# A hybrid layer on eight cores: the own-row products from w_b to w_down turned from plain float32 into three passes over rounded pairs, with six weight slots

## The chip, the cores and the metric

The kernel runs on the 8 cores of one Trainium2 chip, all at the same time and with no exchange between them. The time of a run is the device time of the slowest core, in microseconds.

## The reference

One inference step of a hybrid layer (D = 1024) for a prompt of 1024 rows and 8 decode requests of 16 rows. What matters here is its second half, in which every row stands for itself:

```python
branch_a = y.astype(x.dtype) @ w_a          # y: the state-space branch, 1024 channels
branch_b = o @ w_b                          # o: the attention branch
merged = sigmoid(gate_a) * branch_a + sigmoid(gate_b) * branch_b
x = x + merged @ w_out
hf = rmsnorm(x, norm_ffn_g)
x = x + (silu(hf @ w_gate) * (hf @ w_up)) @ w_down      # D_FF = 2816
g = sigmoid(rmsnorm(x, norm_ple_g) @ w_ple_gate)
x = x + g * (p @ w_ple)
```

Ahead of it stand one input projection (z, xBC, dt, q, k, v and two gates), a causal convolution, an exact chunked scan with 16 heads, and stick-breaking attention with 16 heads of 64 channels. All inputs are float32.

## The kernel before

**Who does what.** Core c owns 128 prompt rows and one decode request of 16 rows, OWN = 144 rows. The keys, values and scan inputs that its rows need from earlier rows (the prefix, ROWS = 1040) it computes itself. Activations lie transposed: 128 channels on the partitions, KT = 8 tiles of channels, rows along the free side.

**Units and blocks.** All weights come as units: 128 x 2048 numbers (1024 KB: 8 row groups k of 256 output columns), or for w_down 128 x 1408 (704 KB: 11 row groups of 128 columns). `UNITS` lists them in order of use: first B, x, k, v (prefix, "split" units) with C, z, q between them, then ga, gb, wb, wa, wo (4 units each), 11 pairs of gate and up, 16 down units, one emb unit, 4 pg units. A unit has one or more blocks, each a PSUM bank filled in two halves; for an own unit the halves are the two tiles of 128 output channels x 144 rows. Four banks are used in turn. Four down units fill one block.

**Two forms of product.** The split units are turned into pairs of rounded numbers (type float32r): ScalarE copies the raw unit to `w_hi` (`split`), VectorE writes raw - w_hi to `w_lo` (`split_lo`), and `passes` issues three matmuls for each row group: hi x hi, hi x lo, lo x hi, 256 to 384 columns wide. Own units (`one_tile`, `down_part`) are multiplied raw, as plain float32: weights stationary, 144 activation columns moving. The profile shows each plain product as two matmul and two weight load records.

**Slots and queues.** Raw units lie in SLOTS = 3 buffers `w_raw`; unit n + 3 is loaded on SP's queue when unit n has been multiplied (or split). The order of all work is one list, `SCHEDULE`, written out by `schedule()` from rules on slots; each engine goes through it and takes its own events in this order. The attention of the last head group runs beside ga and gb.

**After the attention.** wb: VectorE multiplies the bank by sigmoid(gate_b) into `merged`. wa: VectorE multiplies by sigmoid(gate_a) into `x_gained`, GpSimd adds both (`merge_done`). wo: VectorE adds the bank to `x` and scales it by the norm's weight to `x_gained`, ScalarE squares it, GpSimd adds up, one product with ones gives the statistics after the first gate unit. gate and up: VectorE multiplies the bank by 1/rms, ScalarE applies silu to the gate, GpSimd multiplies both into `ffn_act`. down: the same as wo, for the next norm.

## Time and profile before

| what | us |
|---|---|
| median of 2 runs | 790.86 (790.07 to 791.64) |
| the profiled execution, device time | 789.58 |
| its span on the slowest core (core 3) | 788.1 |
| spans of the eight cores | 780.0 to 788.1 |
| TensorE busy | 744.1 (94%) |
| VectorE busy | 310.8 (39%) |
| ScalarE busy | 188.9 (24%) |
| GpSimd busy | 44.8 (6%) |
| moved by DMA | 104.72 MB, 133 GB/s over the span |

The span goes from the first to the last instruction of a core; the device time of the same execution lies 1.5 us around it. The engines work at the same time, so their shares don't add up. Matmul records overlap each other in the trace (a record is longer than the distance to the next start), so the pace of TensorE is read from starts or counts over a stretch, not from the mean length of a record.

### The profile page before, as it was taken

Reading aid. Unit: us, or ns where it says so; the run is one execution under the profiler, and the core shown is the slowest. Engines: PE = TensorE matmul, PEld = TensorE weight load, DVE = VectorE, ACT = ScalarE, POOL = GpSimd, SP = SyncE. Lnnn points to the kernel's source line nnn. Section 1 sums busy time; section 2 is a strip of 40 time slices with the busy share of each in tenths; the row PEclk is TensorE's granted clock in tenths of the full one; section 3 lists DMA queues with packets and bytes.
Section 4 is the critical chain, followed back from the end, with each engine's and each line's share of the span. In section 5 each row is a group of like instructions: output and inputs, shape, how many; then the busy total and the mean of one; then the engine's idle time right before and its main releaser. Section 6 shows DMA issues by size and latency. Waiting matters only on the chain.

```text
span 788.1 us, 14508 instructions; the slowest of 8 cores (780.0 to 788.1 us)
## 1 busy us (share of the span) xinstructions
PE 744.1 (94%) x5505; PEld 697.5 (89%) x5505; DVE 310.8 (39%) x587; ACT 188.9 (24%) x327; POOL 44.8 (6%) x86
## 2 busy tenths in 40 slices
PE   2989999979999989999999999999999999999896
PEld 2979998869998878789889988988899999999895
DVE  4545857565857542731471074015101211110015
ACT  5645131231141313322332132123100110000013
POOL 0000001010200100000000000000001110100000
PEclk9999999999999999999999999999999999999999
DMA  8771140210340204213013120306477777777781
GB/s 243 263 217 67 55 125 37 81 54 1 100 142 1 67 15 138 108 43 119 16 54 109 54 68 2 108 5 221 150 267 267 263 269 263 275 235 224 238 282 69
DMA packets 21650, 104.72 MB, mean 133 GB/s; under 512 B 2560, under 2 KB 6592, under 8 KB 12624
## 3 DMA queue, kind: packets, MB, share of 16 engines
q1 hardware_dynamic: 21584, 103.80, 39.8%
q8 instruction: 47, 0.77, 0.4%
q14 instruction: 19, 0.16, 0.1%
HBM read 100.92 MB, written 2.87 MB: 132 GB/s over the span
## 4 chain that ended last, share of the span: by engine, by line
PE 81%; DMA 6%; DVE 5%; issue 3%; ACT 2%; SPq 1%; DVEq 0%; POOL 0%; ACTq 0%; POOLq 0%
PE bank L699 34%; PE bank L743 29%; DMA x_by_row<-x_rows 4%; PE bank L787 4%; DMA w_raw<-w_down_units 3%; PE bank L988 2%; PE bank L953 2%; PE bank L1006 2%; PE bank L891 2%; PE bank L1014 1%; PE bank L882 1%; SPq L606 1%; ACT L1242 1%; PE bank L905 1%; PE bank L970 0%
## 5 line engine op out<-in xcount | busy, mean ns | idle before, releaser
L699 PE MATMUL bank<-h_hi,w_hi 128*128 128x384 f32 (+1 forms) x480 | 164.5, 343 | 13.8 <-DVE w_lo L1400 13.8
L699 PE MATMUL bank<-h_lo,w_hi 128*128 128x384 f32 (+1 forms) x480 | 155.4, 324 | 0.0
L699 PE MATMUL bank<-h_hi,w_lo 128*128 128x384 f32 (+1 forms) x480 | 154.9, 323 | 0.0
L699 PEld LDWEIGHTS bank<-h_hi,w_hi 128*128 128x128 f32 x480 | 91.6, 191 | 22.1 <-issue 20.9
L743 PE MATMUL bank<-x_gained,w_raw 128*128 128x144 f32 x832 | 102.7, 286 | 0.0
L743 PEld LDWEIGHTS bank<-x_gained,w_raw 128*128 128x128 f32 x832 | 102.2, 190 | 0.0
L699 PEld LDWEIGHTS bank<-h_lo,w_hi 128*128 128x128 f32 x480 | 91.8, 191 | 0.6
L699 PEld LDWEIGHTS bank<-h_hi,w_lo 128*128 128x128 f32 x480 | 91.4, 190 | 0.0
L699 PE MATMUL bank<-w_hi,h_hi 128*128 128x256 f32 (+3 forms) x288 | 82.3, 286 | 0.0
L699 PE MATMUL bank<-w_lo,h_hi 128*128 128x256 f32 (+3 forms) x288 | 81.6, 283 | 0.0
L699 PE MATMUL bank<-w_hi,h_lo 128*128 128x256 f32 (+3 forms) x288 | 81.0, 281 | 0.0
L743 PE MATMUL bank<-h_own,w_raw 128*128 128x144 f32 (+1 forms) x576 | 80.0, 298 | 0.0
L1622 DVE TENSOR_TENSOR_SCAN left<-keep,left 128x512 f32<-128x512 f32 x32 | 41.0, 1281 | 95.8 <-ACT keep L1260 95.7
L743 PEld LDWEIGHTS bank<-h_own,w_raw 128*128 128x128 f32 x576 | 76.0, 198 | 2.9 <-issue 2.4
L699 PEld LDWEIGHTS bank<-w_lo,h_hi 128*128 128x128 f32 (+1 forms) x288 | 51.8, 180 | 0.8
L699 PEld LDWEIGHTS bank<-w_hi,h_hi 128*128 128x128 f32 (+1 forms) x288 | 51.7, 180 | 0.8
L699 PEld LDWEIGHTS bank<-w_hi,h_lo 128*128 128x128 f32 (+1 forms) x288 | 51.7, 179 | 0.8
L787 PE MATMUL bank<-ffn_act,w_raw 128*128 128x144 f32 x352 | 45.3, 288 | 4.0 <-DMA w_raw<-w_down_units 3.8
L787 PEld LDWEIGHTS bank<-ffn_act,w_raw 128*128 128x128 f32 x352 | 43.7, 190 | 5.5 <-issue 5.4
L1272 ACT ACTIVATE weights_t<-bank 128x512 f32<-128x512 f32 (+1 forms) x36 | 20.7, 574 | 66.8 <-PE bank L988 66.4
L1409 DVE TENSOR_TENSOR w_lo<-w_raw,w_hi 128x2048 fp32r<-128x2048 f32 x13 | 29.7, 2285 | 14.2 <-ACT w_hi L1087 14.2
L1460 DVE SCALAR_TENSOR_TENSOR conv_x<-xbc_raw,vectors_sb,conv_x 128x1043 f32<-128x1043 f32 x24 | 31.2, 1302 | 1.5
(227 smaller groups left out, 806.6 us busy)
## 6 DMA issues: line engine op xcount, KB each, us to landing
w_raw<-w_units SPq DMA_DIRECT2D x70, 1024.0 KB, 5.2
w_raw<-w_down_units SPq DMA_DIRECT2D x16, 704.0 KB, 5.6
x_by_row<-x_rows SPq DMA_DIRECT2D x8, 512.0 KB, 8.3
x_in<-x_t SPq DMA_DIRECT2D x4, 768.0 KB, 12.4
k_cache<-k_cache_t SPq DMA_DIRECT2D x4, 512.0 KB, 3.8
v_cache_sb<-v_cache SPq DMA_DIRECT2D x4, 512.0 KB, 5.1
x_in<-x_t SPq DMA_DIRECT2D x2, 544.0 KB, 14.6
w_raw<-w_units SPq DMA_DIRECT2D x2, 512.0 KB, 10.8
```

Source lines behind the costliest of these rows:

```text
L606: sp.dma_start(S.x_in[rb][:, ks, :], x_rows_of(A["x_t"], rb)[:, ks, :]).then_inc(S.x_in_done[rb][j], 16)
L699: last = pe.matmul(out, lhs, rhs, start=(start and m == 0), stop=(stop and m == len(pairs) - 1))
L743: last = pe.matmul(out, raw_tiles(n)[:, k, t * P:(t + 1) * P], rhs(k), start=(k == 0), stop=(k == KT - 1))
L787: last = pe.matmul(out, w[:, k, :], S.act[:, f, :], start=(f == 0), stop=(f == FT - 1))
L891: pe.matmul(S.st[:, 0:HC], S.b_rows[:, c, :], S.dxe[c % 2][:, :], start=(c == 0), stop=(c == CHUNKS - 2))\
L953: last = pe.matmul(S.zb[i][:, :], q[half, pair, 0:P], k[half, pair, keys_], start=True, stop=(part == 0))
L988: last = pe.transpose(out[:, c * P:c * P + m], w[0:m, c * P:(c + 1) * P], S.tables[0:m, 0:m])
L1006: last = pe.matmul(S.ob[64 * i:64 * i + 64, pair * P:(pair + 1) * P], S.v_rows[:, 4 * part + c, (h + i) * HD:(h + i + 1) * HD], w_t[i][:, ...
L1272: last = act.activation(w_t[:, :, 0:m], S.att_tp[:, :].rearrange("p (c m) -> p c m", c=4)[:, :, 0:m], ACT.Copy)
L1409: dve.tensor_tensor(lo, raw, hi.bitcast(F32), ALU.subtract).then_inc(S.lo_done.sem, 1)
L1460: return dve.scalar_tensor_tensor(out, src[:, t:t + n], w, out, ALU.mult, ALU.add)
L1622: dve.tensor_tensor_scan(rev(left, c0, c0 + w), rev(keep, 0, w), rev(keep, 0, w), left[:, c0 + w:c0 + w + 1], ALU.mult, ALU.bypass).then_i ...
```

## The change

All units of wb, wa, wo, gate, up and down are multiplied as rounded pairs in three passes, as the prefix units are; emb, pg, ga, gb, z, q and C stay plain.

- Weights: ScalarE copies each raw unit to one of three `high` buffers (`own_high`; two of them are the prefix's `w_hi`), VectorE writes raw - high over the raw unit itself, in two halves (`own_low`; `low` is the same memory as `raw` under the rounded type). The slot is free when the unit's products are done.
- Slots: from ga on there are DEEP = 6 slots, the three old ones, two in the memory of `w_lo` (free after the last prefix unit) and a new one.
- Activations: ScalarE writes the high parts of `o`, `y`, `merged`, the gained x and the FFN's product; VectorE the low parts of `o`, `y` and x, GpSimd those of `merged` and the FFN's product.
- TensorE: `split_tile` issues three matmuls of 144 columns for each row group; the first unit of each kind (i = 0) does both tiles up to row group 5 and then both tiles for 6 and 7. `down_part` does the same with 11 row groups.
- Order: `around_own` puts `own_hi` for unit n + 3 ahead of the end of unit n, `own_lo` for unit n + 2 behind it.

The diff, cut to its core:

```diff
@@ -126,6 +131,13 @@
 LAST_IN_TWO = (0, 1, 2, (3, 0), (3, 1))
 UNIT_AT = {(u.kind, u.i): n for n, u in enumerate(UNITS)}
 SPLIT_UNITS = [n for n, u in enumerate(UNITS) if u.split]
+OWN_SPLITS = [n for n, u in enumerate(UNITS) if u.kind in OWN_SPLIT_KINDS]
+DEEP_FROM = UNIT_AT["ga", 0]
+SLOT_OF = [n % SLOTS if n < DEEP_FROM + SLOTS else (n - DEEP_FROM) % DEEP for n in range(len(UNITS))]
+SLOT_OF = [(DEEP_FROM + s) % SLOTS if n >= DEEP_FROM + SLOTS and s < SLOTS else s for n, s in enumerate(SLOT_OF)]
+USED_BEFORE = [max((m for m in range(n) if SLOT_OF[m] == SLOT_OF[n]), default=None) for n in range(len(UNITS))]
+NEXT_LOADS = {n: [m for m in range(n + 1, len(UNITS)) if USED_BEFORE[m] == n] for n in range(len(UNITS))}
+NEXT_LOADS[DEEP_FROM - 1] += [n for n in range(DEEP_FROM, len(UNITS)) if USED_BEFORE[n] is None]
 DOWN_UNITS = [n for n, u in enumerate(UNITS) if u.kind == "down"]
 BLOCKS = [(n, i) for n, u in enumerate(UNITS) for i in range(u.blocks)]
...
@@ -227,7 +239,18 @@
 
     for kind, what in (("gate", "ffn"), ("pg", "ple")):
         put(end(kind), ("stat", what))
-        before.setdefault(BLOCK_AT[UNIT_AT[kind, 0], 0], []).append(("norm", what))
+        first = before.setdefault(BLOCK_AT[UNIT_AT[kind, 0], 0], [])
+        if kind == "gate":
+            first += [("own_lo", UNIT_AT[kind, 0] + 2, h) for h in range(2)]
+        first.append(("norm", what))
+
+
+    first = start("ga")
+    for g in range(NG):
+        put(first + 1 + 2 * g, ("y_hi", g))
+        put(first + 2 + 2 * g, ("y_lo", g))
+        put(first + (4 + 3 * g if g < 3 else NE + 3), ("o_hi", g))
+        put(first + (5 + 3 * g if g < 3 else NE + 4), ("o_lo", g))
 
 
     out = []
...
@@ -255,8 +279,30 @@
             n = ev[1]
         elif ev[0] == "block" and not UNITS[ev[1]].split and ev[2] == UNITS[ev[1]].blocks - 1:
             n = ev[1]
-        if n is not None and n + SLOTS < len(UNITS):
-            out.append(("load", n + SLOTS))
+        if n is not None:
+            out += [("load", m) for m in NEXT_LOADS[n] if m < DEEP_FROM + SLOTS or not UNITS[n].split]
+        if ev[0] == "block" and ev[1:] == (DEEP_FROM - 1, UNITS[DEEP_FROM - 1].blocks - 1):
+            out += [("load", m) for m in NEXT_LOADS[DEEP_FROM - 1] if m >= DEEP_FROM + SLOTS]
+    return out
+
+
+def around_own(events):
+
+    last_wo = UNIT_AT["wo", 3]
+    out = []
+    for ev in events:
+        ends = ev[0] == "part" or ev[0] == "block" and ev[2] == UNITS[ev[1]].blocks - 1
+        n = ev[1] if ends else None
+        hi = [("own_hi", n + HIGHS)] if ends and n + HIGHS in OWN_SPLITS else []
+        lo = [("own_lo", n + 2, h) for h in range(2)] if ends and n + 2 in OWN_SPLITS and n + 2 != last_wo + 3 else []
+        if n == last_wo:
+            out += [ev, lo[0], ("x_lo", 3), lo[1]] + hi
+        else:
+            out += hi + [ev] + lo
+        if ends and UNITS[n].kind == "wo" and n != last_wo:
+            out.append(("x_lo", UNITS[n].i))
+        if ends and UNITS[n].kind == "up":
+            out.append(("act_split", UNITS[n].i))
     return out
 
 
...
-    S.raw = [sb(f"w_raw{n}", [P, UNIT]) for n in range(SLOTS)]
+
+
+    def over(name, shape, again, at=ctx):
+        with ExitStack() as first:
+            v = sb(name, shape, at=first)
+        return v, sb(again, shape, F32R, at)
+
+    S.raw, S.low = [list(v) for v in zip(*[over(f"w_raw{n}", [P, UNIT], f"w_low{n}") for n in range(SLOTS)])]
     S.w_hi = [sb(f"w_hi{n}", [P, KT, UC + n * NH], F32R) for n in range(2)]
+    with ExitStack() as first:
+        S.raw += [sb(f"w_raw{SLOTS + n}", [P, UNIT + n * KT * NH], at=first) for n in range(2)]
     S.w_lo = [sb(f"w_lo{n}", [P, KT, UC + n * NH], F32R) for n in range(2)]
+    flat = lambda t: t[:, :, :].rearrange("p k c -> p (k c)")[:, 0:UNIT]
+    S.low += [flat(t) for t in S.w_lo]
+    S.high = [flat(t) for t in S.w_hi]
     S.h_own = sb("h_own", [P, KT, LEAD + OWN])
     S.v_rows, S.v_s = sb("v_rows", [P, CHUNKS, UC]), sb("v_rows_sample", [TD, UC])
 
-    S.y = sb("y", [P, KT, OWN])
...
@@ -592,14 +669,17 @@
 
 def sync_program(nc, sp, S, A):
     def load(n):
-        if n >= SLOTS:
-            sp.wait_ge(*raw_free(S, n - SLOTS))
-        slot = S.raw[n % SLOTS]
+        if USED_BEFORE[n] is not None:
+            sp.wait_ge(*raw_free(S, USED_BEFORE[n]))
+        elif n >= SLOTS:
+
+            sp.wait_ge(*unit_done(S, DEEP_FROM - 1))
+        slot = S.raw[SLOT_OF[n]]
         if UNITS[n].kind == "down":
-            sp.dma_start(slot[:, 0:DOWN], A["w_down_units"][DOWN_UNITS.index(n)]).then_inc(S.raw_in[n % SLOTS], 16)
+            sp.dma_start(slot[:, 0:DOWN], A["w_down_units"][DOWN_UNITS.index(n)]).then_inc(S.raw_in[SLOT_OF[n]], 16)
         else:
             m = n if n < DOWN_UNITS[0] else n - len(DOWN_UNITS)
-            sp.dma_start(slot[:, :], A["w_units"][m]).then_inc(S.raw_in[n % SLOTS], 16)
+            sp.dma_start(slot[:, 0:UNIT], A["w_units"][m]).then_inc(S.raw_in[SLOT_OF[n]], 16)
 
     def x_rows(rb, j):
         ks = slice(PIECES[rb][j][0], PIECES[rb][j][-1] + 1)
...
@@ -743,39 +823,69 @@
             last = pe.matmul(out, raw_tiles(n)[:, k, t * P:(t + 1) * P], rhs(k), start=(k == 0), stop=(k == KT - 1))
         return last
 
+    def split_tile(n, t, x_hi, x_lo, ks=range(KT), ready=None):
+
+        out = acc_of(S, n, 0)[:, t * OWN:(t + 1) * OWN]
+        hi = S.high[OWN_SPLITS.index(n) % HIGHS][:, :].rearrange("p (k c) -> p k c", k=KT)
+        lo = S.low[SLOT_OF[n]][:, 0:UNIT].rearrange("p (k c) -> p k c", k=KT)
+        cols = slice(t * P, (t + 1) * P)
+        for k in ks:
+            if k % 4 == 0 or k == ks[0]:
+                pe.wait_ge(*S.own_lo_done.at((n, k // 4)))
+            if ready and k % 2 == 0:
+                pe.wait_ge(*ready(k // 2))
+            for m, (w, x) in enumerate(((hi, x_hi), (hi, x_lo), (lo, x_hi))):
+                last = pe.matmul(out, w[:, k, cols], x(k), start=(t == 0 and k == 0 and m == 0), stop=(k == KT - 1 and m == 2),
+                                 skip_group_check=True)
+        return last
+
+    def split_product(n, part, x_hi, x_lo, ready=None):
+
+        if UNITS[n].i:
+            return split_tile(n, part, x_hi, x_lo, ready=ready)
+        for t in range(2):
+            last = split_tile(n, t, x_hi, x_lo, (range(6), range(6, KT))[part], ready)
+        return last
+
     def own_product(n, i, t):
         u = UNITS[n]
+        if u.kind == "wb":
+            for j in range(4):
+                pe.wait_ge(*S.o_lo_done.at(j))
+            return split_product(n, t, lambda k: S.o_hi[:, k, :], lambda k: S.o_lo[:, k, :])
+        if u.kind == "wa":
+            for j in range(4):
+                pe.wait_ge(*S.y_lo_done.at(j))
+            return split_product(n, t, lambda k: S.y_hi[:, k, :], lambda k: S.y_lo[:, k, :])
+        if u.kind == "wo":
+            return split_product(n, t, lambda k: S.m_hi[:, k, :], lambda k: S.m_lo[:, k, :],
+                                 S.merged_lo.at)
+        if u.kind in ("gate", "up"):
+            return split_product(n, t, lambda k: S.xg_hi[:, k, :], lambda k: S.xg_lo[:, k, :],
+                                 lambda i: S.xg_done.at(("ffn", i)))
+        if u.kind == "down":
+            return down_part(n) if t else None
         pe.wait_ge(*raw_arrived(S, n))
         if u.kind == "C":
             pe.wait_ge(*S.h_own_done.all())
             return one_tile(n, t, lambda k: S.h_own[:, k, :], LEAD + OWN)
         if u.kind in ("z", "q", "ga", "gb"):
             return one_tile(n, t, lambda k: S.h_own[:, k, LEAD:])
-        if u.kind == "wb":
-            pe.wait_ge(*S.o_done.at(3))
-            return one_tile(n, t, lambda k: S.o[:, k, :])
-        if u.kind == "wa":
-            return one_tile(n, t, lambda k: S.y[:, k, :])
-        if u.kind == "wo":
-            return one_tile(n, t, lambda k: S.merged[:, k, :], ready=S.merge_done.at)
-        if u.kind in ("gate", "up"):
-            return one_tile(n, t, lambda k: S.xg[:, k, :], ready=lambda i: S.xg_done.at(("ffn", i)))
         if u.kind == "pg":
             return one_tile(n, t, lambda k: S.xg[:, k, :], ready=lambda i: S.xg_done.at(("ple", i)))
         if u.kind == "emb":
             pe.wait_ge(S.own_in, 32)
-            w = S.raw[n % SLOTS][:, :].rearrange("p (k c) -> p k c", k=PLE // P)
+            w = S.raw[SLOT_OF[n]][:, 0:UNIT].rearrange("p (k c) -> p k c", k=PLE // P)
             cols = slice((2 * i + t) * P, (2 * i + t + 1) * P)
             return passes(acc_of(S, n, i)[:, t * OWN:(t + 1) * OWN],
                           [(w[:, k, cols], S.p_t[:, k, :]) for k in range(PLE // P)])
-        return down_part(n) if t else None
 
     def down_part(n):
 
         q = UNITS[n].i % 4
         block = n - q + 3
-        w = S.raw[n % SLOTS][:, 0:DOWN].rearrange("p (k c) -> p k c", c=P)
-        pe.wait_ge(*raw_arrived(S, n))
+        hi = S.high[OWN_SPLITS.index(n) % HIGHS][:, 0:DOWN].rearrange("p (k c) -> p k c", c=P)
+        lo = S.low[SLOT_OF[n]][:, 0:DOWN].rearrange("p (k c) -> p k c", c=P)
         if q == 0:
             pe.wait_ge(*bank_free(block, 0))
         half = FT // 2
...
@@ -784,7 +894,10 @@
             f = (q % 2) * half + k
             if UNITS[n].i < 2:
                 pe.wait_ge(*S.act_done.at(f // 2))
-            last = pe.matmul(out, w[:, k, :], S.act[:, f, :], start=(f == 0), stop=(f == FT - 1))
+            if k * P in DOWN_HALVES:
+                pe.wait_ge(*S.own_lo_done.at((n, DOWN_HALVES.index(k * P))))
+            for m, (w, x) in enumerate(((hi, S.act_hi), (hi, S.act_lo), (lo, S.act_hi))):
+                last = pe.matmul(out, w[:, k, :], x[:, f, :], start=(f == 0 and m == 0), stop=(f == FT - 1 and m == 2))
         return last
 
     def bank_free(n, i):
...
@@ -1148,6 +1261,34 @@
     def read_sigmoid(n, out, i):
         act.wait_ge(*S.done.at((n, 0)))
         act.activation(out[:, 2 * i:2 * i + 2, :], own_block(n), ACT.Sigmoid).then_inc(S.read_a.sem, 1)
+
+    def own_high(n):
+
+        m = n - HIGHS
+        act.wait_ge(*raw_arrived(S, n))
+        act.wait_ge(*unit_done(S, m if m in OWN_SPLITS else DEEP_FROM - 1))
+        size = DOWN if UNITS[n].kind == "down" else UNIT
+        act.activation(S.high[OWN_SPLITS.index(n) % HIGHS][:, 0:size], S.raw[SLOT_OF[n]][:, 0:size], ACT.Copy)\
+           .then_inc(S.own_hi_done.sem, 1)
+
+    def high_of(out, src, ready, done):
+        def step(i):
+            act.wait_ge(*ready(i))
+            act.activation(out[:, 2 * i:2 * i + 2, :], src[:, 2 * i:2 * i + 2, :], ACT.Copy).then_inc(done.sem, 1)
+        return step
+
+    y_high = high_of(S.y_hi, S.y, S.y_done.at, S.y_hi_done)
+    o_high = high_of(S.o_hi, S.o, S.o_done.at, S.o_hi_done)
+    merged_high = high_of(S.m_hi, S.merged, S.merge_done.at, S.merged_hi)
+
+    def x_high(i):
+        for k in (2 * i, 2 * i + 1):
+            ins = act.activation(S.xg_hi[:, k, :], S.x[:, k, :], ACT.Copy, scale=S.vec[:, VEC["ffn"]][:, k:k + 1])
+        ins.then_inc(S.x_hi_done.sem, 1)
+
+    def act_high(m):
+        act.wait_ge(*S.act_made.at(m))
+        act.activation(S.act_hi[:, 2 * m:2 * m + 2, :], S.gs[m % 2][:, :, :], ACT.Copy).then_inc(S.act_hi_done.sem, 1)
 
     def squares(what, i, ready):
 
...
@@ -1639,6 +1784,29 @@
 
     def two(t, i):
         return t[:, 2 * i:2 * i + 2, :]
+
+    def own_low(n, h):
+
+        dve.wait_ge(*S.own_hi_done.at(n))
+        cols = (slice(0, DOWN_HALVES[1]), slice(DOWN_HALVES[1], DOWN))[h] if UNITS[n].kind == "down" else slice(h * HALF, (h + 1) * HALF)
+        dve.tensor_tensor(S.low[SLOT_OF[n]][:, cols], S.raw[SLOT_OF[n]][:, cols], S.high[OWN_SPLITS.index(n) % HIGHS][:, cols].bitcast(F32), ALU.subtract)\
+           .then_inc(S.own_lo_done.sem, 1)
+
+    def low_of(out, v, hi, ready, done):
+        def step(i):
+            dve.wait_ge(*ready.at(i))
+            dve.tensor_tensor(two(out, i), two(v, i), two(hi, i).bitcast(F32), ALU.subtract).then_inc(done.sem, 1)
+        return step
+
+    y_low = low_of(S.y_lo, S.y, S.y_hi, S.y_hi_done, S.y_lo_done)
+    o_low = low_of(S.o_lo, S.o, S.o_hi, S.o_hi_done, S.o_lo_done)
+
+    def x_low(i):
+        dve.wait_ge(*S.x_hi_done.at(i))
+        for k in (2 * i, 2 * i + 1):
+            ins = dve.scalar_tensor_tensor(S.xg_lo[:, k, :], S.x[:, k, :], S.vec[:, VEC["ffn"]][:, k:k + 1],
+                                           S.xg_hi[:, k, :].bitcast(F32), ALU.mult, ALU.subtract)
+        ins.then_inc(S.xg_done.sem, 1)
 
     def norm(what):
         j = ("ffn", "ple", "final").index(what)
...
@@ -1810,12 +1979,21 @@
             add_up("ffn" if kind == "wo" else "ple", m if kind == "wo" else m // 4)
         if kind == "wa":
             pool.wait_ge(*S.read_v.at((n, 0)))
-            pool.tensor_tensor(S.merged[:, pair, :], S.merged[:, pair, :], S.xg[:, pair, :], ALU.add).then_inc(S.merge_done.sem, 1)
+            v = S.merged[:, pair, :]
+            pool.tensor_tensor(v, v, S.xg[:, pair, :], ALU.add).then_inc(S.merge_done.sem, 1)
+            pool.wait_ge(*S.merged_hi.at(m))
+            pool.tensor_tensor(S.m_lo[:, pair, :], v, S.m_hi[:, pair, :].bitcast(F32), ALU.subtract).then_inc(S.merged_lo.sem, 1)
         elif kind == "up":
             g = S.gs[m % 2][:, :, :]
             pool.wait_ge(*S.gate_sig.at(m))
             pool.wait_ge(*S.read_v.at((n, 0)))
-            pool.tensor_tensor(S.act[:, pair, :], g, S.us[m % 2][:, :, :], ALU.mult).then_inc(S.act_done.sem, 1)
+            pool.tensor_tensor(g, g, S.us[m % 2][:, :, :], ALU.mult).then_inc(S.act_made.sem, 1)
+
+    def act_low(m):
+        pool.wait_ge(*S.act_hi_done.at(m))
+        pair = slice(2 * m, 2 * m + 2)
+        pool.tensor_tensor(S.act_lo[:, pair, :], S.gs[m % 2][:, :, :], S.act_hi[:, pair, :].bitcast(F32), ALU.subtract)\
+            .then_inc(S.act_done.sem, 1)
 
     pool.memset(S.eps[:, :], EPS)
     pool.memset(S.ones[:, :], 1.0).then_inc(S.setup.sem, 1)
```

## Rows read from the trace of the kernel before

**Rows 1.** Busy time of each engine by stretch; (x) counts instructions, PEclk is the granted clock.
```profile
core 3: us, PE busy (x) PEld busy (x) DVE busy (x) ACT busy (x) POOL busy (x), PEclk, DMA share, GB/s
523.23:574.46 51.23, 51.23 (x409) 44.73 (x408) 18.53 (x23) 13.71 (x28) 0.00 (x0) 0.97 0.48 162
574.46:621.99 47.53, 47.28 (x387) 47.10 (x386) 6.54 (x17) 1.74 (x4) 5.60 (x9) 1.00 0.77 264
621.99:708.55 86.56, 86.56 (x708) 86.53 (x707) 11.62 (x25) 8.26 (x15) 9.00 (x12) 1.00 0.76 262
708.55:757.94 49.39, 45.32 (x354) 43.58 (x353) 3.33 (x11) 1.33 (x3) 3.25 (x6) 1.00 0.74 230
```

**Rows 2.** Chain that ended last: start, us, what.
```profile
626.40 82.32 PE bank L743 x672
...
716.88 6.61 DMA w_raw<-w_down_units
```

**Rows 3.** Timeline of TensorE: start, us, engine, line, what, count; w_b, then w_a.
```profile
574.46 15.84 PE L743 MATMUL bank<-o,w_raw 128*128 128x144 f32 x128
...
590.14 15.84 PE L743 MATMUL bank<-y,w_raw 128*128 128x144 f32 x128
```

**Rows 4.** Waits from 520 us on: total us, times, longest.
```profile
PE bank L787 <- DMA w_raw<-w_down_units: 3.8, 5, 1.6
```

**Rows 5.** Timeline at the end of w_a.
```profile
606.16 0.46 DVE L1705 TENSOR_TENSOR x_gained<-bank,sig_a 128x288 f32<-128x288 f32 x1 [3.46 <-PE bank L743]
606.76 0.79 POOL L1813 TENSOR_TENSOR merged<-merged,x_gained 128x288 f32<-128x288 f32 x1 [3.13 <-DVE x_gained L1705]
```

**Rows 6.** Rounded products by width: 256 and 384 columns (timeline), 272 columns (busy by stretch).
```profile
359.78 0.28 PE L699 MATMUL bank<-w_hi,h_lo 128*128 128x256 f32 x1
...
363.88 0.28 PE L699 MATMUL bank<-w_lo,h_hi 128*128 128x256 f32 x1
...
379.74 0.34 PE L699 MATMUL bank<-h_lo,w_hi 128*128 128x384 f32 x1
...
381.50 0.34 PE L699 MATMUL bank<-h_hi,w_lo 128*128 128x384 f32 x1
...
52.00:72.00 20.00, 20.00 (x160) 1.00 0.34 116
```

**Rows 7.** Timeline of loads and matmuls for the cached values, 32 moving columns.
```profile
353.33 0.97 PEld L1014 LDWEIGHTS bank<-weights_t,v_cache_sb 128*128 128x128 f32 x8
...
353.33 1.08 PE L1014 MATMUL bank<-weights_t,v_cache_sb 128*128 128x32 f32 x8
```

**Rows 8.** Groups of weight loads by form: busy us, mean ns of one.
```profile
L743 PEld LDWEIGHTS bank<-x_gained,w_raw 128*128 128x128 f32 x832 | 102.2, 190 | 0.0
L699 PEld LDWEIGHTS bank<-h_hi,w_lo 128*128 128x128 f32 x480 | 91.4, 190 | 0.0
...
L1006 PEld LDWEIGHTS bank<-weights_t,v_rows 128*64 128x64 f32 x256 | 13.6, 136 | 3.0 <-issue 1.5
...
L699 PEld LDWEIGHTS bank<-w_lo,h_hi 128*16 128x16 f32 x32 | 3.0, 94 | 0.8
...
L959 PEld LDWEIGHTS bank<-masks_bf,ident_bf 128*128 128x128 bf16 x16 | 0.9, 97 | 6.1 <-issue 6.1
```

**Rows 9.** Groups of ScalarE and of VectorE by form: busy us, mean ns.
```profile
L1087 ACT ACTIVATE w_hi<-w_raw 128x2048 fp32r<-128x2048 f32 x13 | 24.8, 1910 | 11.1 <-DMA w_raw<-w_units 7.3 <-PE bank L699 3.8
...
L1157 ACT ACTIVATE x_sq<-x 128x288 f32<-128x288 f32 x11 | 4.9, 442 | 99.4 <-DVE x L1708 97.6 <-DVE x L1665 1.8
...
L1400 DVE TENSOR_TENSOR w_lo<-w_raw,w_hi 128x1024 fp32r<-128x1024 f32 x2 | 2.5, 1226 | 1.0 <-ACT w_hi L1076 1.0
```

**Rows 10.** Timeline of the last attention steps.
```profile
562.30 0.39 ACT L1272 ACTIVATE weights_t<-bank 128x256 f32<-128x256 f32 x1
...
564.24 0.40 PE L1012 MATMUL bank<-weights_t,v_rows_sample 16*128 16x32 f32 x2
```

**Rows 11.** Busy time in a stretch of 256-column products after a change of clock.
```profile
497.67:498.31 0.64, 0.64 (x4) 0.64 (x4) 0.00 (x0) 0.53 (x3) 0.00 (x0) 0.50 0.91 326
```

More of the change, by code:

```diff
@@ L69 @@
 SLOTS = 3
+DEEP = 6
+HALF = UNIT // 2
+DOWN_HALVES = (0, 6 * P)
+HIGHS = 3
+OWN_SPLIT_KINDS = ("wb", "wa", "wo", "gate", "up", "down")
 FIRST_BLOCKS = 6
@@ L247, in schedule @@
         seq.append(ev)
+    seq = around_own(seq)
     out = []
@@ L444, in allocate @@
     with ExitStack() as here:
+        S.act_hi, S.act_lo = [sb(n, [P, FT, OWN], F32R, here) for n in ("ffn_act_hi", "ffn_act_lo")]
+        S.gs, S.us = [[sb(f"{n}{m}", [P, 2, OWN], at=here) for m in range(2)] for n in ("gate_s", "up_s")]
+        S.emb = sb("embedding", [P, KT, OWN], at=here)
+    with ExitStack() as here:
         def att(name, shape, dt=F32):
@@ L460, in allocate @@
     S.w0_in = [sem(f"first_unit_in{j}") for j in range(len(PIECES[0]))]
-    S.raw_in = [sem(f"raw_in{n}") for n in range(SLOTS)]
+    S.raw_in = [sem(f"raw_in{n}") for n in range(DEEP)]
     S.vec_in, S.const_in, S.dt_in = sem("vectors_in"), sem("const_in"), sem("w_dt_in")
@@ L516, in raw_arrived, with unit_done @@
 def raw_arrived(S, n):
-    return S.raw_in[n % SLOTS], 16 * (n // SLOTS + (n % SLOTS != 0))
+    return S.raw_in[SLOT_OF[n]], 16 * sum(SLOT_OF[m] == SLOT_OF[n] for m in range(1, n + 1))
+def unit_done(S, n):
+    return S.done.at((n, UNITS[n].blocks - 1)) if UNITS[n].blocks else S.part_done.at(n)
 def first_part(j):
@@ L541, in raw_free @@
         return split_done(S, SPLIT_UNITS.index(n))
[L542 to L544 removed]
+    return unit_done(S, n)
 def block_read(S, b):
@@ L1709, in block @@
             dve.wait_ge(*read.at((n, i)))
-            gained("ffn" if kind == "wo" else "ple", q)
+            if kind == "down":
+                gained("ple", q)
         elif kind in ("gate", "up"):
```

42 lines of the change are left out of this document (28 added, 14 removed).

## The prediction

> **What bounds the kernel now.** I read the stage table first [rows 1]. The changed products lie in three of its stretches, from 574.46 to 757.94 us: 47.53 + 86.56 + 49.39 = 183.5 us of the 788.1 us span. TensorE is busy for all of them except about 4.3 us, while VectorE is busy for 21.5 us, ScalarE for 11.3 and GpSimd for 17.9. The chain of waits [rows 2] agrees: it runs through TensorE, except for three pieces of 6 to 8 us put down to the `w_down` transfers, the first of which stands in the rows. So in this stretch the time is set by how fast TensorE starts matmuls, and the question is what a product costs in each form.
>
> A plain product here is two matmul records. The product of w_b is 4 units x 2 tiles x 8 row groups = 64 products and has 128 records. They take from 574.46 to 590.14 us, when w_a starts [rows 3], so a record takes 15.68 / 128 = 122.5 ns and a product 245 ns. The changed stages hold 64 (w_b) + 64 (w_a) + 64 (w_out) + 352 (gate and up: 22 units x 16) + 176 (down: 16 x 11) = 720 products. 720 x 245 ns = 176.4 us; one statistics product adds 0.25 us. The remaining 183.5 - 176.7 = 6.8 us is waiting: 6.3 in the down stage (49.39 - 352 x 0.1225 = 6.27), where TensorE waited for w_down five times, 3.8 us in all, with the restart of its sequencer beside it [rows 4], and the rest at the start of w_out, where GpSimd's last merge comes late [rows 5]. Gate and up wait for nothing: (704 + 2) x 0.1225 = 86.5 us.
>
> **Part 1: TensorE's new instructions.** Each product becomes three matmuls on rounded numbers: high weights with high and with low activations, then low weights with high activations. That is 720 x 3 = 2160 matmuls, each with its own load of 128 x 128 stationary numbers, and each only 144 columns wide. The prefix stage already uses this form, but never under 256 columns. There the pace goes by columns alone [rows 6]: 256 wide, 35 starts from 359.78 to 363.88 us give 117 ns; 272 wide, 160 matmuls in 20 us give 125 ns; 384 wide, 10 starts from 379.74 to 381.50 give 176 ns. That is 0.458 ns a column in all three, with nothing fixed on top. Extended to 144 columns it would be 66 ns, three passes 198 ns, and the change would be a gain.
>
> But the line can't be extended that far, because under it lies another limit: loading the stationary side. The rows that show it are the cached values [rows 7]. They have 128 x 128 stationary numbers and only 32 moving columns, two records to a product as every plain float32 product. Eight loads take 0.97 us with the last one 0.19 long, so they start 0.78 / 7 = 111 ns apart; the matmuls (1.08 us, the last 0.28 as those of [rows 6]) start 114 ns apart. Streaming isn't what limits them: at w_b's 122.5 ns for 144 columns, 32 would take 27 ns. Is a load of rounded numbers as slow? The groups of loads [rows 8] say yes: 187 to 191 ns long for 128 columns of `w_hi`, `w_lo` or `h_hi`, 190 for a float32 one; 94 for 16 columns of rounded numbers; 136 for 64 plain ones. Plain and rounded lie on one line of (190 - 94) / 112 = 0.86 ns a column, or 110 ns for 128 columns. At 256 columns of moving data this hides behind 117 ns of streaming, at 144 it doesn't hide behind 66. So a matmul of the new form costs the load: I take 113 ns, between 111 and 114, which is the nearest row with a narrow moving side. The low bound is 107, a nanosecond under what the slope between the loads of 64 and of 128 columns gives (54 / 64 x 128 = 108); the high one 122.5, the pace at which 144 columns with these loads have been seen to run.
>
> **Sum of part 1.** 2160 x 113 ns = 244.1 us, against 176.4. Bounds: 231.1 and 264.6.
>
> The Trainium skill has a rule that would give the other answer: "TensorE: Matmul & The Clock Gate", section "Weight-path perf modes", says that a fast weight load is used by itself for 128 weights of a type that isn't FP32. The trace has one such group, the bf16 identity, at 97 ns a load; the rounded loads at 187 to 191 ns don't show it. What that would give here is the first rival.
>
> **Part 2: what else the TensorE stream meets.** Waiting for w_down goes away. A down unit is 704 KB; it now comes every 11 x 0.245 = 2.7 us, which asks for 267 GB/s where the stretches ran at 262 to 264 [rows 1]. At 11 x 3 x 0.113 = 3.7 us it asks for 193 GB/s, and six slots in place of three start transfers earlier: -6.3 us. A gate or up unit (1024 KB) now comes every 3.92 us and will come every 5.4. The wait at w_out: first unit's part 0 takes both tiles up to the sixth row group, 12 x 3 x 0.113 = 4.1 us, before the last pair is needed. What is late next is the chain behind w_a's last block: ScalarE first has a queued `own_high` (1.91, which waits for the same block), then the copy of merged (0.44), then GpSimd's subtraction (0.79), with semaphores some 3.5 us [rows 5, 9]. Covered by 0.6 us; were the cover gone it would show as the difference. At gate 0 the chain is: residual add 0.46, half an `own_low` 1.23, two `x_low` of 144 columns, under 0.4 each since 288 columns take 0.46: 2.5 us, under the same 4.1. Down unit 0 and 1 need the last pair of `act` only after 3.7 + 3.1 = 6.8 us; the chain (multiply by 1/rms 0.46, product 0.79, `own_high` 1.91 queued ahead, copy 0.44, subtraction 0.79) takes about 4 us. All three cost nothing as long as a product takes over 0.3 us.
>
> **Part 3: the weight splitting.** 34 units of 1024 KB get a ScalarE copy of 1.91 us and a VectorE subtraction in two halves of 1.23 us; 16 down units about 0.7 of that [rows 9]. Per gate or up unit: ScalarE 1.91 + some 0.9 of its other work, VectorE 2.45 + 0.46, against 5.4 us of TensorE; per down unit 1.35 and 1.7 against 3.7. The copy for a unit waits for the product three units back and so starts two units ahead of need; the subtraction comes one unit ahead. What is queued behind `own_high` on ScalarE are silu and the squares, behind `own_low` on VectorE the reading of the next accumulator; with four banks in turn TensorE isn't held by these. Cost nothing. On SP, the loads of the three further units are put ahead of the transfers of x and p, which are wanted only at w_out: nothing.
>
> **Part 4: beside the last attention group (523 to 574 us).** Here VectorE gets eight subtractions of 288 columns (0.46 each) and ScalarE eight copies (0.44), plus the first `own_high` and `own_low`. TensorE is never idle there now [rows 1], but the chain of scores, scan and turned weights is tight: `own_high` for the first w_b unit (1.91 us) is queued just ahead of the copy of the turned weights that now runs from 562.30 to 562.69 and for which the values at 564.24 wait [rows 10]. 562.69 + 1.91 = 564.6, so 0.4 us or a little more. For the rest I allow 1 us, bounds 0 to 4: in all +1.5. The tail after 757.94 us holds no changed instruction and stays.
>
> **Sum.** 244.1 (new) + 0.25 (statistics) - 183.5 (old, with its waits) + 1.5 = +62.3 us. The profiled execution took 789.58 us around its span of 788.1; the median of the runs is 790.86, 1.3 above it, so the median should become 853. With the bounds (183.2 is 183.5 less the statistics): 231.1 - 183.2 + 0 = +47.9, 838.8; 264.6 - 183.2 + 4 = +85, 876, and 2 to 4 us more where the covers of part 2 fail. Own range 838 to 880. A change of 2% (15.8 us) is about what these measurements can tell from none.
>
> **The rivals.**
> (a) The load of rounded numbers isn't the limit, and a matmul costs 66 ns. For: the straight line through three widths, and no row in which rounded loads are seen at their limit. Against: the equal lengths of plain and rounded loads, and 111 ns where loads are the limit. TensorE would need 142.6 us, but the transfers then decide. The three stretches moved 12.5 + 22.7 + 11.4 = 46.6 MB; at 267 GB/s that is 174.5 us, less 11.8 for three more units that lie in the slots when w_b starts: 163 us, -20.5, with 1.5 of waiting 772 us. It decides below 183.2 / 2160 = 85 ns a matmul; between 78 and 85 the time stays within 2%. The fast weight load of the Trainium skill is this case.
> (b) The load isn't hidden behind the matmul before it: 111 + 66 = 177 ns a matmul, 382 us, about 991 us. For it speaks nothing in the prefix; against it that a plain 144-column record starts every 122.5 ns [rows 3], where a load of 111 and a stream that can't be much shorter than the 122.5 would add to over 200. The Trainium skill, "TensorE: Matmul & The Clock Gate", section "The mechanism", says that loads overlap matmuls in flight only where the row group differs; by that the sum would be this one, and the 122.5 ns contradict it.
> (c) Under 256 columns the rounded form has no speed of its own, and each pass costs what a plain product does, 245 ns. No row has a narrower one, so the upper end is open by the trace: 2160 x 0.245 = 529 us, about 1138 us. Against it: the three widths show no growing overhead.
> (d) The waits of part 2 and 3 join up, so that splitting a unit (1.91 + 2.45 + semaphores, 4.6 us) sets the pace. At 5.4 us a unit it can't; it would decide only in (a), and lies in the range otherwise.
>
> **How the numbers follow.** The forecast 0.81; (a) 0.11, of which 0.02 ends within 2%; (b) 0.03; (c) 0.05. The range of the forecast alone leaves out 0.19, so it is the range: 838 to 880. Faster by over 2%: 0.09; within: 0.02; slower: 0.89.
>
> **What the changed profile would show.** Matmuls on `w_high` and `w_low` tiles starting 111 to 115 ns apart; loads still 187 to 190 ns long, back to back; w_b to down 240 to 250 us; idle for w_down gone; a DMA rate near 190 GB/s through gate, up and down; everything to 523 us unchanged. Starts 66 to 85 ns apart would make the prediction wrong, as would a new wait on `own_low` at each unit, or a granted clock at its lower level (1.2 GHz) over long stretches: at that level the 256-column matmuls start 213 ns apart, three in 0.64 us [rows 11].

## The result and the profile after

| | before | changed |
|---|---|---|
| median | 789.74 us (10 runs, 786.29 to 792.94) | 866.11 us (11 runs, 847.26 to 927.84) |
| ratio to before | | 1.0743, interval 1.0714 to 1.0772 |
| profiled execution, device time | 789.58 us | 851.2 us |
| its span, slowest core | 788.1 us (core 3) | 849.7 us (core 6) |
| spans of the eight cores | 780.0 to 788.1 us | 841.7 to 849.7 us |

The ratio leaves out executions in which a die ran at a lower clock, of which the changed kernel had several; without them it takes 847 to 850 us, and 789.74 x 1.0743 = 848.4 us is the figure to hold against the forecast of 853. The change costs 58.7 us.

Where they went is best read from the start of w_b to the start of the embedding product, on every core. Before, that stretch is 180.6 to 183.5 us long (182.1 on average); after, it is 242.0 us on each of the eight. That is +59.9 us, which is the difference within what these runs can tell (the interval of the ratio reaches 2.3 us to each side). On the slowest core, by stage (columns as in [rows 1]):

```profile
core 6: us, PE busy (x) PEld busy (x) DVE busy (x) ACT busy (x) POOL busy (x), PEclk, DMA share, GB/s
577.61:625.01 47.40, 47.11 (x423) 46.99 (x422) 24.39 (x25) 17.53 (x13) 10.83 (x8) 1.00 0.58 204
625.01:760.79 135.78, 135.78 (x1216) 135.78 (x1217) 78.50 (x84) 61.64 (x61) 31.13 (x27) 1.00 0.53 183
760.79:819.75 58.96, 58.96 (x529) 58.96 (x529) 30.73 (x40) 20.76 (x18) 8.49 (x7) 1.00 0.65 221
```

TensorE is idle for 0.29 us only, VectorE is busy in 134 of the 242 us in place of 21.5, the transfers run at 183 to 221 GB/s in place of 230 to 264, and the granted clock is at its upper level throughout. (The first row holds w_b, w_a and the first matmuls of w_out.) The chain has no transfer in it any more, where the kernel before had three pieces of `w_down` transfers (the first is in [rows 2]). From w_b to w_down its only pieces off TensorE are those of the merge at the end of w_a, up to 625.01 us:

```profile
577.87 42.85 PE bank L838 x384
620.88 0.47 DVE x_gained L1873
...
621.48 1.66 POOL merged L1983
623.22 0.45 ACT merged_hi L1277
...
623.81 1.07 POOL merged_lo L1985
...
625.01 22.98 PE bank L838 x204
...
648.28 112.51 PE bank L838 x1008
760.79 58.96 PE bank L900 x528
```

42.85 / 384, 112.51 / 1008 and 58.96 / 528 all give 111.6 to 111.7 ns a matmul. The starts one by one, in gate and up (start, duration as modelled, instruction; us):

```profile
649.75 0.28 PE L838 MATMUL bank<-x_gained_hi,w_hi 128*128 128x144 f32 x1
649.86 0.28 PE L838 MATMUL bank<-x_gained_lo,w_hi 128*128 128x144 f32 x1
649.97 0.28 PE L838 MATMUL bank<-x_gained_hi,w_lo 128*128 128x144 f32 x1
650.08 0.27 PE L838 MATMUL bank<-x_gained_hi,w_hi 128*128 128x144 f32 x1
```

And one group of its loads (busy us, mean ns of one), 192 ns long each, near the 190 of [rows 8]:

```profile
L838 PEld LDWEIGHTS bank<-x_gained_lo,w_hi 128*128 128x128 f32 x240 | 46.2, 192 | 0.0
```

A product costs three starts, 0.33 us, against 0.245 before. The same pace as the loads of [rows 7] had, 111 ns, with 144 moving columns in place of 32.

### The profile page after: what moved, and what is told of

The parts are those of the page before. It is cut to its first block, busy times and chain, and to the rows that moved or that the text cites. A ratio compares the mean times of both kernels' runs of the same rounds, so it can differ in the third digit from the quotient of the medians.

```text
span 849.7 us, 16652 instructions; the slowest of 8 cores (841.7 to 849.7 us)
## 1 busy us (share of the span) xinstructions
PE 810.0 (95%) x6225; PEld 766.1 (90%) x6225; DVE 430.4 (51%) x695; ACT 284.9 (34%) x408; POOL 77.4 (9%) x101
## 4 chain that ended last, share of the span: by engine, by line
PE 87%; DVE 5%; issue 3%; ACT 3%; DMA 2%; POOL 0%; DVEq 0%; SPq 0%; ACTq 0%; POOLq 0%
PE bank L779 35%; PE bank L838 21%; PE bank L823 9%; PE bank L900 7%; PE bank L1101 2%; PE bank L1066 2%; PE bank L1119 2%; PE bank L1004 1%; DMA w_raw<-w_units 1%; PE bank L1127 1%; PE bank L995 1%; ACT L1387 1%; DMA x_by_row<-x_rows 1%; PE bank L1018 0%; PE bank L1083 0%
## 5 line engine op out<-in xcount | busy, mean ns | idle before, releaser
L823 PE MATMUL bank<-h_own,w_raw 128*128 128x144 f32 (+1 forms) x544 | 75.0, 297 | 0.0
L823 PEld LDWEIGHTS bank<-h_own,w_raw 128*128 128x128 f32 x544 | 71.6, 198 | 2.9 <-issue 2.4
L838 PE MATMUL bank<-x_gained_hi,w_hi 128*128 128x144 f32 x240 | 66.4, 277 | 0.0
L1271 ACT ACTIVATE w_hi<-w_raw 128x2048 fp32r<-128x2048 f32 (+1 forms) x26 | 45.0, 1730 | 62.5 <-PE bank L838 47.8
L838 PE MATMUL bank<-x_gained_lo,w_hi 128*128 128x144 f32 x240 | 65.9, 275 | 0.0
L838 PEld LDWEIGHTS bank<-x_gained_lo,w_hi 128*128 128x128 f32 x240 | 46.2, 192 | 0.0
L838 PEld LDWEIGHTS bank<-x_gained_hi,w_hi 128*128 128x128 f32 x240 | 46.1, 192 | 0.0
L838 PE MATMUL bank<-x_gained_hi,w_low 128*128 128x144 f32 x160 | 44.1, 276 | 0.0
L1417 ACT ACTIVATE weights_t<-bank 128x512 f32<-128x512 f32 (+1 forms) x36 | 20.7, 574 | 65.1 <-PE bank L1101 64.8
```

The costliest lines, as they stand in the source:

```text
L823: last = pe.matmul(out, raw_tiles(n)[:, k, t * P:(t + 1) * P], rhs(k), start=(k == 0), stop=(k == KT - 1))
L838: last = pe.matmul(out, w[:, k, cols], x(k), start=(t == 0 and k == 0 and m == 0), stop=(k == KT - 1 and m == 2), skip_group_check=True)
L1271: act.activation(S.high[OWN_SPLITS.index(n) % HIGHS][:, 0:size], S.raw[SLOT_OF[n]][:, 0:size], ACT.Copy)\
L1417: last = act.activation(w_t[:, :, 0:m], S.att_tp[:, :].rearrange("p (c m) -> p c m", c=4)[:, :, 0:m], ACT.Copy)
```

## The experiments

The edits are cut to their core: where one changes the matmuls of `split_tile`, the same edit stands in `down_part` for w_down. The runs with six slots alone and with bf16 pairs have six executions each, the others one.

**Half of the moving columns.** Are the 111 ns a pace by columns, which only narrow matmuls have, or the load of 128 columns?

```diff
+                if (k, m) not in ((0, 0), (KT - 1, 2)):
+                    o_, x_ = out[:, 0:OWN // 2], x_[:, 0:OWN // 2]
```

> The changed kernel, with 72 of the 144 moving columns in all three passes of w_b to w_down (only the first and the last matmul of each accumulation keep 144), so half the rows of these products are left out. Same loads, same transfers, same splitting. Theory (the 128-column weight load sets the pace): starts stay 111 ns apart, w_b to down stays at 242 us, the time at 849 (within 3 us). Rival 1 (a matmul of rounded numbers under 256 columns has a slower rate per column, 111 / 144 = 0.77 ns): 55 ns a matmul, about 120 us of TensorE, then the transfers decide at about 163 us, about 770 us in all. Rival 2 (every matmul of this form costs 111 ns whatever it loads and streams): the same as the theory; the run with half the weights tells them apart.

Measured: 1066.34 us. Neither the theory's 849 nor the rival's 770. The timeline of TensorE at the start of w_b shows both answers one after the other:

```profile
573.87 0.28 PE L841 MATMUL bank<-o_hi,w_hi 128*128 128x72 f32 x1
573.98 0.28 PE L841 MATMUL bank<-o_lo,w_hi 128*128 128x72 f32 x1
574.09 0.28 PE L841 MATMUL bank<-o_hi,w_low 128*128 128x72 f32 x1
...
576.66 0.28 PE L841 MATMUL bank<-o_lo,w_hi 128*128 128x72 f32 x1
576.77 0.36 PE L841 MATMUL bank<-o_hi,w_low 128*128 128x72 f32 x1
576.94 0.41 PE L841 MATMUL bank<-o_hi,w_hi 128*128 128x72 f32 x1
577.16 0.41 PE L841 MATMUL bank<-o_lo,w_hi 128*128 128x72 f32 x1
577.37 0.41 PE L841 MATMUL bank<-o_hi,w_low 128*128 128x72 f32 x1
```

For the first 3 us the starts of matmuls 72 wide are 111 ns apart: with half the columns the pace is the same, so it isn't a pace by columns. Then they are 213 ns apart, and stay so to the end of w_down. The granted clock by stretch goes with it (busy us, records, clock):

```profile
560.00:574.00 14.00, 14.00 (x116) 1.00 0.50 178
574.00:580.00 6.00, 6.00 (x43) 0.74 0.52 179
580.00:585.00 5.00, 5.00 (x25) 0.50 0.58 198
...
900.00:1000.00 100.00, 100.00 (x470) 0.50 0.31 101
```

The clock fell to its lower level (1.2 GHz) while TensorE issued matmuls of 72 columns without a gap. It did so on each of the eight cores by itself: w_b starts there at 570.3 to 574.4 us, the clock falls at 574.1 to 578.4 and comes back only behind w_down, at 1030.4 to 1037.6. At that level a start costs 213 ns, about 2160 x 0.213 = 460 us; the stretch measures 455.5 to 458.4. So the fall goes with this stage on every core, but it was seen in one execution, and why it fell stays open. The expectation missed it, for an edit that takes work away. The prediction named a fallen clock as what would make it wrong; the changed kernel, at 144 columns, has 1.00 in all three rows of its stage table.

**Half of the stationary columns.** This separates the load from a fixed cost of each matmul.

```diff
+                if (k, m) not in ((0, 0), (KT - 1, 2)):
+                    w_, o_ = w[:, k, t * P:t * P + 64], out[0:64, :]
```

> The changed kernel, with 64 of the 128 stationary columns in all three passes of w_b to w_down (only the first and the last matmul of each accumulation keep 128), so half the output channels are left out. The moving side keeps 144 columns. Theory (the load sets the pace): the load records fall from 192 to about 137 ns, a load costs 55 ns and streaming 144 columns at 0.458 ns decides, 66 ns a matmul; TensorE needs 143 us, so the transfers decide instead, at about 163 us: about 770 us, with waits for weights showing in gate, up and down. Rivals 1 (slower rate per narrow column) and 2 (a fixed cost of a matmul): starts stay 111 ns apart, 849 us.

Measured: 764.64 us, and the stretch 157.3 to 158.1 us long on the eight cores. The timeline of TensorE in w_b:

```profile
578.89 0.23 PE L841 MATMUL bank<-o_hi,w_hi 128*64 128x144 f32 x1
578.95 0.23 PE L841 MATMUL bank<-o_lo,w_hi 128*64 128x144 f32 x1
579.02 0.23 PE L841 MATMUL bank<-o_hi,w_lo 128*64 128x144 f32 x1
...
579.98 0.23 PE L841 MATMUL bank<-o_lo,w_hi 128*64 128x144 f32 x1
580.05 0.27 PE L841 MATMUL bank<-o_hi,w_lo 128*128 128x144 f32 x1
580.16 0.27 PE L841 MATMUL bank<-o_hi,w_hi 128*128 128x144 f32 x1
```

A group of loads in gate and up, 135 ns long with 64 columns where the one above has 192 with 128:

```profile
L841 PEld LDWEIGHTS bank<-x_gained_lo,w_hi 128*64 128x64 f32 x240 | 32.5, 135 | 0.0
```

16 starts from 578.89 to 579.98 are 68 ns apart, where 66 was expected from the line of [rows 6]; between the two matmuls that keep 128 columns it is 110 again. So the theory holds and both rivals fall: the same instruction with the same 144 moving columns costs 68 or 111 ns by its stationary side alone. The clock stays at 1.00.

One part of the expectation missed: the transfers were to decide, at 163 us. TensorE is busy for 153.9 to 154.4 us of the stretch, since 152 matmuls keep 128 columns (152 x 0.111 + 2008 x 0.068 = 153 us), and from 580 to 620 us the transfers moved 293 GB/s, more than the 267 they were priced at.

**The third pass alone narrowed.** The first experiment in a milder form, in which the clock might stay up.

```diff
+                if m == 2 and k < KT - 1:
+                    o_, x_ = out[:, 0:OWN // 2], x_[:, 0:OWN // 2]
```

> The changed kernel with 72 of the 144 moving columns in the third pass alone (low weights with high activations) of w_b to w_down; so for half of the rows the low parts of the weights are left out. A sixth of the streamed columns goes. Theory (the load sets the pace, at either level of the clock): if the clock stays at its upper level, starts stay 111 ns apart in all three passes and the stretch stays 242 us, 847 to 850 us in all. Rival (a pace by columns when narrow): 111 + 111 + 55 = 277 ns a product, 200 us, about 807 us. If the clock falls to its lower level as with 72 columns in all passes: 213 ns a start, 460 us, about 1066 us; with 120 columns on average in place of 72 I expect that it stays up (7 in 10).

Measured: 850.49 us, and a stretch of 242.0 us on each core, as in the changed kernel. A sixth of the streamed columns gone changes nothing, with the clock at 1.00. The starts of a product are now uneven, 0.08 us behind the narrow one and 0.15 behind the next, and add up to the same:

```profile
649.91 0.24 PE L841 MATMUL bank<-x_gained_hi,w_lo 128*128 128x72 f32 x1
649.99 0.31 PE L841 MATMUL bank<-x_gained_hi,w_hi 128*128 128x144 f32 x1
650.14 0.27 PE L841 MATMUL bank<-x_gained_lo,w_hi 128*128 128x144 f32 x1
650.25 0.24 PE L841 MATMUL bank<-x_gained_hi,w_lo 128*128 128x72 f32 x1
```

**One load for two passes.** The high weights are loaded twice in a product, for the high and for the low activations.

```diff
-                last = pe.matmul(out, w[:, k, cols], x(k), start=(t == 0 and k == 0 and m == 0), stop=(k == KT - 1 and m == 2),
+                if m == 1:
+                    continue
+                x_ = pair(k) if m == 0 else x(k)
+                o_ = acc_of(S, n, 0)[:, t * OWN:(t + 2 - m // 2) * OWN]
+                last = pe.matmul(o_, w[:, k, cols], x_, start=(t == 0 and k == 0 and m == 0), stop=(k == KT - 1 and m == 2),
```

> The changed kernel with two matmuls a product in place of three: the high weights are loaded once and multiplied with 288 columns at once (two neighbouring tiles of the high activations stand in for the high and low parts of one), then the low weights with 144. The products with low activations are so left out and the numbers are not the reference's; columns streamed and work of the other engines stay as they are. Theory: 288 columns take 132 ns and hide the next load, 144 take 66 and don't, so a product costs 132 + 111 = 243 ns, 175 us for the 720, as much as the plain ones did: about 783 us. Rival (the columns streamed decide, 0.77 ns each): no gain, 432 columns x 0.77 = 333 ns, 849 us. Rival (the load isn't hidden behind a wide matmul either): 132 + 66 + 2 x 111 less, about 400 ns a product, over 880 us.

Measured: 787.22 us (783 expected), the stretch 178.1 to 178.2 us, 3 us over the 175. For 1.4 us of these TensorE is idle: it reaches the last pair of `merged` sooner, and the merge at the end of w_a, in the chain below, is no longer covered. The chain shows 256 matmuls of w_b and w_a in 31.28 us, 122 ns each on average and 244 ns a product, where 132 + 111 = 243 was expected:

```profile
577.73 31.28 PE bank L844 x256
609.78 1.66 POOL merged L1993
612.11 1.06 POOL merged_lo L1995
...
630.62 82.17 PE bank L844 x672
712.79 43.00 PE bank L910 x352
```

As many columns streamed as in the changed kernel, a third fewer loads, and 64 us less. The three products on float32r pairs can so be brought to about the price of a plain product; as the low activations were stood in for, this is a price and not a finished kernel.

**The six slots alone.** The kernel before, with nothing of the change but the slots.

```diff
+SLOT_OF = [n % SLOTS if n < DEEP_FROM + SLOTS else (n - DEEP_FROM) % DEEP for n in range(len(UNITS))]
-        if n >= SLOTS:
-            sp.wait_ge(*raw_free(S, n - SLOTS))
+        if USED_BEFORE[n] is not None:
+            sp.wait_ge(*raw_free(S, USED_BEFORE[n]))
```

> The kernel before with one part of the change alone: six weight slots from ga on (two of them in the memory of w_lo), products plain as before. Theory: the waits for w_down (6.3 us of the down stage) go, since three more units lie ready when w_b starts and 46.6 MB less 3.1 move in 183 us at up to 267 GB/s; the changed stretch falls from 183.5 to about 177.5 us, the median from 790 to about 784, ratio 0.992 (0.990 to 0.995). Rival (the transfers as a whole decide, at their rate, and more slots only shift where the waiting is): part of it remains, 786 to 788. Rival (the extra transfers beside the last attention group cost what they save): 790.

Measured: 785.04 us, ratio 0.9947 (0.9928 to 0.9965), a little less gain than the 0.992 expected, within the range given. The down stage is 43.12 us long with TensorE busy in all of it, where [rows 1] had 49.39 us with TensorE busy for 45.32:

```profile
710.22:753.34 43.12, 43.12 (x355) 43.12 (x354) 3.33 (x10) 1.33 (x3) 3.24 (x6) 1.00 0.83 265
```

The stretch is 177.2 us on all cores against 182.1 on average: 4.9 us. The 6.3 us I had read belong to core 3, which had one of the longest stretches. So of the change's two parts, one gains 4 to 5 us and the other loses some 64 (242.0 - 177.2 = 64.8).

**Pairs of another type.** If the load is what costs, a type whose load is short should bring the three passes below the plain price.

```diff
-        S.high.append(sb("w_high_last", [P, UNIT], F32R, here))
-        S.o_hi, S.y_hi = [sb(n, [P, KT, OWN], F32R, here) for n in ("o_hi", "y_hi")]
+        S.high.append(sb("high_bf_last", [P, 2 * UNIT], BF16, here))
+        S.o_hi, S.y_hi = [sb(n, [P, 2 * KT, OWN], BF16, here) for n in ("o_hi", "y_hi")]
...
+        dve.tensor_tensor(high[:, UNIT + cols.start:UNIT + cols.stop], S.raw[SLOT_OF[n]][:, cols], high[:, cols], ALU.subtract)
```

> The changed kernel with the pairs in bf16 in place of float32r: high and low parts of weights and activations are rounded to bf16 (high and low weights share one buffer, the raw unit is not overwritten), three passes as before, so the products keep some 16 bits of each factor in place of 24. Same number of matmuls, columns, transfers and splitting steps. Theory (the weight load sets the pace of the changed kernel): a bf16 load record is 97 ns long for 128 columns, as long as a rounded one of 16 columns, so the load costs about 30 ns and streaming 144 columns decides, 60 to 66 ns a matmul, 130 to 143 us for the 2160; the transfers and the merges then set the stretch, at the 158 us that the run with half the weights took or a little less: 760 to 768 us, ratio to the kernel before 0.965 to 0.973. Rival (a narrow matmul has a pace of its own, 111 ns): 849 us. The granted clock should stay at its upper level as with half the weights, where matmuls of 144 columns also followed each other every 70 ns; if it falls as with half the moving columns, over 1000 us.

Measured: 756.57 us, ratio to before 0.9587 (0.9561 to 0.9613), better than the 0.965 to 0.973 expected. It beats both kernels, at the price of keeping only what two bf16 numbers hold of each factor. The chain in w_b:

```profile
576.02 12.00 PE bank L838 x192
```

A group of its loads in gate and up, with the idle time before them:

```profile
L838 PEld LDWEIGHTS bank<-x_gained_hi,high_bf 128*128 128x128 bf16 x720 | 45.4, 98 | 6.4 <-issue 6.0
```

Busy time by stretch in gate and up and in the down projection (columns as in [rows 1]):

```profile
625.00:690.00 65.00, 61.33 (x956) 59.59 (x954) 60.89 (x62) 46.91 (x43) 26.48 (x20) 1.00 0.93 303
690.00:728.00 38.00, 37.02 (x562) 36.38 (x560) 31.87 (x46) 21.05 (x19) 8.93 (x9) 1.00 0.94 308
```

A load record is 98 ns long in place of 192, and 192 matmuls take 12.00 us, 62.5 ns each. That is near the 68 ns of the half-weights run; whether the load or the streaming sets the 62.5, this run doesn't show, and as the moving side changed its type too, it is the half-weights run that singles out the load. TensorE needs 2160 x 0.0625 = 135 us; the stretch is 147.0 to 149.3. In the rest TensorE waits, with VectorE busy in 61 of 65 us and the transfers filling 93% of their engines at 303 GB/s; which of these ends its waits was not separated. The Trainium skill, "TensorE: Matmul & The Clock Gate", section "Weight-path perf modes", gives a fast weight load to 128 weights of types other than FP32. The trace agrees for bf16, with 98 ns; float32r behaves, by its 192 ns records, as FP32.

**GpSimd beside VectorE.** In the changed kernel GpSimd's merge takes 1.65 us where [rows 5] has 0.79.

```diff
+        if h == 0 and UNITS[n - 2].kind == "wa":
+            dve.wait_ge(*S.merge_done.at(UNITS[n - 2].i))
```

> The changed kernel with one wait more: behind a w_a block VectorE's subtraction of the low weights starts only when GpSimd's merge of that block is done. Theory (GpSimd's merge takes 1.65 us in place of 0.79 because VectorE's subtraction runs beside it): the merge takes 0.79 us again for w_a's four blocks, while GpSimd's product of gate and up, which is not changed, stays at 1.65; the 0.3 us of waiting at w_out go; time 849 within its noise. Rival (GpSimd is slower for another reason, as the place of its operands): 1.65 us as before.

Measured: 847.91 us; the merges of w_a, now ordered ahead of the subtraction (min/median/max in ns):

```profile
L1985 POOL TENSOR_TENSOR merged<-merged,x_gained x4: 800/804/806, 602.6 to 618.7; 128x288 f32<-128x288 f32 x4
```

And GpSimd's product in gate and up, whose neighbours weren't touched:

```profile
L1992 POOL TENSOR_TENSOR gate_s<-gate_s,up_s x11: 1382/1649/1653, 651.0 to 758.2; 128x288 f32<-128x288 f32 x11
```

So GpSimd's merge takes twice its time while VectorE subtracts beside it, and once the subtraction is moved it has its old length. GpSimd's own subtraction behind the merge now runs beside VectorE's for its whole length and takes 1.08 us, where it took 1.06 with 0.4 us beside it: not every GpSimd instruction is stretched to twice its time, and no row has this one with VectorE idle. The Trainium skill's page "SBUF — State Buffer", section "Who interferes with whom", says that a VectorE instruction with two inputs in SBUF contends with a GpSimd instruction that reads SBUF; the trace agrees, with 0.80 us alone and 1.65 us beside a subtraction. The wait at w_out, 0.29 us in the changed kernel, is gone too, and the stretch is 241.5 us in place of 242.0.

## Why the prediction was right

**The pace of the new form** was the step that decided, and it was right in its mechanism and to 1.2% in its size: 113 ns forecast, 111.6 measured, -3.0 us over 2160 matmuls. It came from the cached values' loads [rows 7], not from the three widths of the same form [rows 6], whose line goes to 66 ns. Both readings of the trace are true; the experiments put each to work: the line of [rows 6] holds where the stationary side has 64 columns (68 ns) or 288 columns move (244 ns a product), the loads where it has 128 and 144 move. All three rivals for the pace, (a) with 66 ns, (b) with 177 and (c) with 245, are ruled out by 111.6 ns; the half-weights run shows why (a) failed, as there the pace becomes what (a) had taken for all.

One leg of the argument was weaker than the prediction made it. It read the price of a load also from the length of its record (190 ns for 128 columns, 94 for 16). The kernel before has 128-column loads of another length, those of its transposes, four in 0.48 us with a mean of 140 ns each:

```profile
530.32 0.48 PEld L988 LDWEIGHTS bank<-tables_sb,weights 128*128 128x128 f32 x4
```

They start (0.48 - 0.14) / 3 = 113 ns apart, about as far as the 190 ns ones of [rows 7]; whether for their loads or for their streaming, these rows don't tell. The same step goes with records of both lengths, so a length alone doesn't give the price of a load. What carried the forecast are the starts in [rows 7].

**The sum.** 853 was 4.6 us over 848.4. Too high were the pace by 3.0 us, the kernel before by 1.1 (790.86 from two runs, 789.74 from ten) and the time ahead of w_b by 1.0 (1.5 allowed, 0.5 seen). The other way went 1.4 us for the old stretch (183.5 is core 3's, 182.1 the average of the eight) and 0.29 for a wait at w_out that had been put at nothing. So errors of both signs partly cancelled, and a part of the nearness is luck. The 1.2 us that are left over are within the interval of the ratio.

**What goes with the plain form.** The waits for w_down went, as forecast, and the transfers slowed to 183 to 221 GB/s, forecast near 190. The size was off: 6.3 us is core 3's, the average of the eight gains 4.9 by the slots alone.

**The covers.** Splitting 50 units beside TensorE costs nothing, as forecast: no wait for `own_low` in the stretch. One cover failed: the chain behind w_a's last block was to take 3.5 us under 4.1, with ScalarE's queued `own_high` (1.91) as its longest piece. That copy ran from 620.80 us and was done in time; the path went through VectorE's product and GpSimd's merge, which took 1.65 in place of 0.79, and then the subtraction, 1.06 in place of 0.79. The chain took 4.2 us (from 620.72, the end of w_a, to 624.88), the cover 36 x 0.1116 = 4.0, and TensorE waited 0.29 us. The terms that were mis-sized are GpSimd's, since I took its durations from a stage in which VectorE was idle.

**Beside the attention.** I allowed 1.5 us. w_b begins at 569.3 to 575.2 us before and at 569.6 to 577.6 after, on average 0.5 us later, which is less than the cores differ among themselves. In the six further runs that have the same copies there, w_b begins at 571.9 to 572.9 us on average, against 572.7 before and 571.8 with the six slots alone. So the 1.5 us can't be told from nothing.

**Where the rivals' prices were off.** In (a) I let the transfers decide at 267 GB/s, 163 us. With bf16 pairs they moved 303 and 308 GB/s in the rows above and the stretch took 147 to 149 us; with half weights it took 157 to 158. The 262 to 264 GB/s of [rows 1] were what TensorE asked for and not what the transfers can do.

**The clock.** That it might fall was named without a chance. It stayed up at 144 columns in the profiled execution; in the first experiment, with fewer columns and otherwise the same instructions, it fell, and the time was 217 us above the changed kernel's 849.

## What to carry to other kernels

Before a product is split into more passes, price each pass as the larger of its streaming and its weight load, and look for the load's own price in a row whose moving side is so narrow that nothing else can set the pace. A form that is cheap at 256 moving columns and more says nothing about 144: with 128 x 128 float32r weights the load alone is 111 ns and three passes cost 0.33 us. What brought them down here were fewer loads (one for two passes, 0.24 us a product) and a type that loads faster (bf16, 62 ns a pass, with fewer bits kept). Take durations for work that will run side by side from rows in which it does.
